# Moving weight-sum copies, ring loads, pieces and turned rows of a two-layer decoder kernel

### What is the reference?

```python
D_MODEL, SEQ, D_FF, N_EXPERTS, TOP_K = 1024, 256, 3584, 8, 2

def swiglu(h, w_gate, w_up, w_down):
    return (jax.nn.silu(h @ w_gate) * (h @ w_up)) @ w_down

# reference(), with the loop over the two layers written out
h = x
h = h + gated_deltanet(rms_norm(h, a_norm[0]), a_w_in[0], ...)      # chunks of 64, 8 heads
h = h + swiglu(rms_norm(h, ffn_norm[0]), dense_w_gate[0], dense_w_up[0], dense_w_down[0])
k_sh, v_sh = shared_kv(h, kv_norm, kv_w, k_norm)
h = h + sliding_window_attention(rms_norm(h, b_norm[0]), k_sh, v_sh, ...)
h = h + moe_swiglu(rms_norm(h, ffn_norm[1]), moe_router[0], moe_w_gate[0], moe_w_up[0], moe_w_down[0])
return h
```

### Which lines change?

The turns of a pair come after other blocks, and their splits one step earlier in the order of ScalarE and VectorE. The second half of the first copies for the sums, and the adds, are issued later on GpSimd's queue. The third ring unit of the dense layer goes to a slot that is not in use and no longer waits for the output projection. The pieces of the plain pair are made two at a time.

```diff
--- before.py
+++ after.py
@@ -127,8 +127,8 @@
 
     s = pair_at(p, "up")
     if p in PLAIN:
-        return [s + 2, s + 3, s + 5, s + 6]
-    return [s + 5, s + 7, s + 8, s + 9]
+        return [s + 2, s + 4, s + 6, s + 8]
+    return [s + 5, s + 8, s + 10, s + 12] if p < PAIRS else [s + 5, s + 7, s + 8, s + 9]
 
 
 def silus_before(p):
@@ -162,7 +162,7 @@
     n = m // 2
     if n == NB // 2 - 1:
         return 0, m % 2
-    return DSLOTS[n if n < SHORT else (n - SHORT) % 6], m % 2
+    return DSLOTS[n if n < 6 else (n - SHORT) % 6], m % 2
 
 
 def block_uses(m):
@@ -702,7 +702,9 @@
                         sp.wait_ge(proj_mm, 16)
                     elif m < 6:
                         sp.wait_ge(vn_mm, 2)
-                    elif m < NB - 2 and block_before(m) < 0:
+                    elif m < 8:
+                        sp.wait_ge(o_mm, 4)
+                    elif m < 12:
                         sp.wait_ge(wo_mm, 4)
                     elif m < NB - 2:
                         sp.wait_ge(d_used, block_before(m) + 1)
@@ -808,7 +810,6 @@
             pool.wait_ge(cst_rest, 16)
             landed(pool, 1)
             sums_start(0, [0, 1])
-            landed(pool, 2)
             def proj_low(f):
 
                 pool.wait_ge(p_wh, nth(f) + 1)
@@ -819,7 +820,6 @@
                 last.then_inc(p_wl, 1)
 
             proj_low(6)
-            sums_start(0, [2, 3])
             for g in range(4):
                 level_mask(1, g)
             for g in range(4):
@@ -829,13 +829,14 @@
                 for g in range(4):
                     level_mask(lv, g)
                 if lv == 3:
-                    sums_add(0, 0)
+                    sums_start(0, [2, 3])
                 if lv == 4:
                     for g in range(4):
                         pool.tensor_tensor(X[2][:, 4 * g:4 * g + 4, :], X[2][:, 4 * g:4 * g + 4, :],
                                            C("up_incl").unsqueeze(1).to_broadcast([P, 4, P]), ALU.mult
                                            ).then_inc(cm_ready, 1)
-                    sums_add(0, 1)
+                    sums_add(0, 0)
+            sums_add(0, 1)
             landed(pool, 7)
             pool.wait_ge(sums_done, 16 * SUMS)
             sums_start(1, range(4))
@@ -846,8 +847,9 @@
             pool.wait_ge(pow_out, powers[0])
             pool.dma_start(ROUTER, moe_router[0].rearrange("(k p) n -> p k n", p=P)).then_inc(rt_in, 16)
             power(sm(193, 1))
-            sums_add(1, 2)
-            sums_add(1, 3)
+            for qd in (2, 3):
+                pool.wait_ge(d_used, pair_at(1, "up") + 2 * (qd - 2))
+                sums_add(1, qd)
             pool.dma_start(rows_dram.ap()[S:S + P, :], c_zero).then_inc(rows_out, 16)
 
             def both_parts(qd):
@@ -1412,6 +1414,7 @@
                 hidden_turns(m + 3)
                 pe.wait_ge(part_v, 4 * qd + 1)
                 product(m + 4, B_BANK, mixed(2))
+                hidden_turns(m + 4)
                 pe.wait_ge(first_out, 2 * qd + 2)
                 product(m + 5, C_BANK, mixed(3))
                 hidden_turns(m + 5)
@@ -2161,7 +2164,7 @@
                     act.activation(SUMH, SRAW.rearrange("p o (k q) -> p o k q", q=P), ACT.Copy).then_inc(dx_high, 1)
                 for p in range(1, PAIRS + 1):
                     for g, after in enumerate(turns_after(p)):
-                        if m == after + 5:
+                        if m == after + 4:
                             hidden_high(2 * p - 1 + g // 2, g % 2)
                 for qd in range(QUADS):
                     s = quad_at(qd)
@@ -2175,7 +2178,7 @@
                                 quad_silu(qd, i)
                 for p in PLAIN:
                     for i in range(4):
-                        if m == pair_at(p, "gate") + 5 + i:
+                        if m == pair_at(p, "gate") + 5 + i // 2 * 2:
                             plain_silu(p, i // 2, i % 2)
                 if m < NB:
                     dense_high(m)
@@ -2902,7 +2905,7 @@
                         fourth_sum(qd)
                 for p in PLAIN:
                     for i in range(4):
-                        if m == pair_at(p, "up") + 5 + i:
+                        if m == pair_at(p, "up") + 5 + i // 2 * 2:
                             plain_hidden(p, i // 2, i % 2)
                 if m < NB:
                     dense_low(m)
```

### What does the profiler show before the change?

The page is one execution under the profiler, slowest core; times in us unless marked ns, Lnnn a source line. Parts: engine busy times, 40 slices in busy tenths (PEclk is TensorE's granted clock), DMA queues, the critical chain, the costliest instruction groups (busy, mean ns, idle before and its releaser), DMA issues.

```text
span 1501.0 us, 20262 instructions
## 1 busy us (share of the span) xinstructions
PE 1472.6 (98%) x7852; PEld 1229.2 (82%) x7852; DVE 1252.3 (83%) x1091; ACT 976.9 (65%) x873; POOL 154.6 (10%) x103
## 2 busy tenths in 40 slices
PE   9999999898999999999999999999999999999998
PEld 7899987787887788888888888888888888888886
DVE  5977766788978789889889898898898988988985
ACT  4455535465556567777777687776777677767673
POOL 0480120011212000000000000000000000000000
PEclk9999999999999999999999999999999999999999
DMA  8568779565462399999999999999999999999990
GB/s 281 169 174 220 282 141 374 174 235 187 158 240 96 152 348 393 397 381 395 396 382 393 391 374 380 385 369 380 382 383 369 391 382 361 392 383 359 395 362 30
DMA packets 195561, 466.58 MB, mean 311 GB/s; under 512 B 6060, under 2 KB 6352, under 8 KB 195499
## 3 DMA queue, kind: packets, MB, share of 16 engines
q1 hardware_dynamic: 184656, 434.31, 77.7%
q0 software_dynamic: 10352, 30.98, 8.2%
q10 hardware_dynamic: 490, 0.42, 0.1%
HBM read 458.86 MB, written 24.67 MB: 322 GB/s over the span
## 4 chain that ended last, share of the span: by engine, by line
PE 87%; issue 5%; DMA 3%; DVE 2%; POOL 2%; ACT 1%; SPq 0%; DVEq 0%; POOLq 0%; ACTq 0%
PE bank L1803 14%; PE bank L1805 14%; PE bank L1804 14%; PE bank L1788 7%; PE bank L1790 7%; PE bank L1789 7%; PE bank L935 4%; PE bank L1022 2%; DMA ring<-in_a_w_in 2%; PE bank L1026 1%; PE bank L1027 1%; PE bank L1028 1%; PE bank L1496 1%; POOL xbuf L865 1%; DMA ring<-in_dense_w_gate 1%
## 5 line engine op out<-in xcount | busy, mean ns | idle before, releaser
L3099 DVE TENSOR_TENSOR ring_r<-ring,buf_r 128x2048 fp32r<-128x2048 f32 x336 | 751.4, 2285 | 28.0 <-ACT buf_r L2301 28.0
L2301 ACT ACTIVATE buf_r<-ring 128x2048 fp32r<-128x2048 f32 x336 | 629.3, 1914 | 51.3 <-PE bank L1790 43.4
L1803 PE MATMUL bank<-ring_r,buf_r 128*128 128x512 f32 x896 | 354.8, 396 | 0.3 <-DVE buf_r L3219 0.3
L1805 PE MATMUL bank<-buf_r,buf_r 128*128 128x512 f32 x896 | 349.9, 390 | 0.0
L1804 PE MATMUL bank<-buf_r,buf_r 128*128 128x512 f32 x896 | 349.2, 390 | 0.0
L1805 PEld LDWEIGHTS bank<-buf_r,buf_r 128*128 128x128 f32 x896 | 168.2, 188 | 35.8
L1804 PEld LDWEIGHTS bank<-buf_r,buf_r 128*128 128x128 f32 x896 | 168.6, 188 | 33.4
L1803 PEld LDWEIGHTS bank<-ring_r,buf_r 128*128 128x128 f32 x896 | 168.5, 188 | 33.5 <-DVE buf_r L3219 0.4
L1788 PE MATMUL bank<-ring_r,buf_r 128*128 128x512 f32 x440 | 173.0, 393 | 0.1
L1790 PE MATMUL bank<-buf_r,buf_r 128*128 128x512 f32 x440 | 171.6, 390 | 0.0
L1789 PE MATMUL bank<-buf_r,buf_r 128*128 128x512 f32 x440 | 171.3, 389 | 0.0
(11 more groups left out here) (411 smaller groups left out, 2037.2 us busy)
## 6 DMA issues: line engine op xcount, KB each, us to landing
ring<-in_moe_w_gate SPq DMA_DIRECT2D x56, 2048.0 KB, 10.1
ring<-in_moe_w_up SPq DMA_DIRECT2D x56, 2048.0 KB, 10.6
ring<-in_moe_w_down SPq DMA_DIRECT2D x56, 2048.0 KB, 10.4
ring<-in_a_w_in SPq DMA_DIRECT2D x8, 2048.0 KB, 9.9
ring<-in_dense_w_down SPq DMA_DIRECT2D x14, 1024.0 KB, 5.2
ring<-in_dense_w_gate SPq DMA_DIRECT2D x12, 1024.0 KB, 12.6
ring<-in_dense_w_up SPq DMA_DIRECT2D x12, 1024.0 KB, 7.2
weight_sums<-in_dense_w_gate POOLq DMA_DIRECT2D x8, 1024.0 KB, 8.7
```

The lines of the kernel that those rows point to most:

```text
L1803: pe.matmul(o, xh, low[:, c], start=k == 0, stop=False)
L1805: ins = pe.matmul(o, xh, high[:, c], start=False, stop=k == KT - 1)
L2301: act.activation(HB[m % NHB], half_words(m, U_MOE), ACT.Copy).then_inc(m_wh, 1)
L3099: dve.tensor_tensor(half_low(m, U_MOE), half_words(m, U_MOE), HB[m % NHB], ALU.subtract).then_inc(m_wl, 1)
```

### What were the times without the change?

| what | value |
|---|---|
| three runs | 1501.05, 1503.91, 1504.5 us |
| profiled execution: its own time, its span | 1502.78 us, 1501.0 us |
| PE (TensorE matmul) busy | 1472.6 us, 98% |
| DVE (VectorE) busy | 1252.3 us, 83% |
| ACT (ScalarE) busy | 976.9 us, 65% |
| POOL (GpSimd) busy | 154.6 us, 10% |
| granted TensorE clock, mean | 0.996 |

### Did it help?

Run time went up by 1.1%.

The changed kernel takes 1518.63 us, the median of four runs (1517.6 to 1520.89). The kernel before takes 1503.12 us over its four. The ratio is 1.0106 with a 95% interval of 1.0089 to 1.0124: slower by about 1%. The forecast was 1491 us, 13 us under the 1503.91 us of the first three runs.

The account below looks back on a forecast made before the run. TensorE was taken to bound the first 450 us, so idle removed there arrives at the end. Waits of 3 + 4.7 + 7.4 us and 1.5 of clock, less 3, were given as 13 us: 1491 us, range 1484 to 1501.

Parts of the forecast that it names:

- 4.7 us of gain: At 230 to 240 us: TensorE's 2.8 us idle and 1.9 us lost to its lower clock would both go.
- take off 3 us: Estimated deduction of 3 us from the gain, for waits that the new order of splits and turns opens.
- The ring: At 230 to 240 us: the 15.73 us gate-piece load starts earlier in an unused slot; with later adds, 4.7 us.
- The adds: At 230 to 240 us: accumulating adds that meet the gate-piece load wait for later blocks; with its new slot, 4.7 us.
- The turns: Turns wait 3.8 us for GpSimd's hidden pieces, 3.6 us for VectorE's; moved later: 7.4 us, plus 1.5 us of clock.
- the 2.4 us idle at 280 us: At 280 to 290 us: idle at a product of the first quad, not at a turn; left in place.
- The first copies: At 70 to 80 us: copies beside a 14.26 us weight load move behind the level-3 masks; 3 of 3.8 us gained.
- The other side that was named: First-sum adds delay GpSimd's powers; TensorE could wait 15 us or more, about 1508 us; slower by over 0.3%: chance 0.08.

### Why was the prediction wrong?

**The main cause.** Weights reach the dense layer as blocks of 1 MB, numbered in the order in which TensorE uses them, through a ring of slots that are filled again when their block has been used. The change gave blocks 6 to 11 unused slots, and so made the loads of blocks 17, 18 and 19 late; and it started the accumulating adds of the second weight sums at the same moment, so that these loads ran slowly. Together they opened a stall of TensorE of 33.5 us at 264 us, and about 2 us more were lost behind it at half clock. With the old slots alone put back the kernel took 1481.87 us, 1.3% under the kernel before (ratio 0.9868), and the stall was gone; the changed kernel took 1518.63 us. With the adds alone put back it took 1502.11 us and the stall was 17.7 us. Without the new slots there is no stall; late adds double it.

**The step that failed.** The prediction booked 4.7 us of gain for moving the adds to later blocks and the slow gate load into an unused slot, and put the price of both at nothing. That price was about 35.5 us: 33.5 us of wait and 2 us of slow matmuls. Two runs agree with it: the changed kernel was 15.5 us slower than the kernel before, and with the old slots put back it was 20.0 us faster, which is 35.5 us between them. The prediction did take off 3 us, but for waits that the new order of splits and turns would open. In the kernel with the old slots, which has that new order, TensorE waited for nothing of that size: its longest wait behind 200 us was 1.3 us, the rest of an old one. (The terms of the forecast add up to 13.6 us and not 13, and 1.9 of the 4.7 us are clock and not wait; neither matters here.)

**The ring: a gain, and a price that was not counted.** The gain was real. With the new slots and the adds at their old place, the 2.8 us wait at 230 us was gone, so either of the two edits closes that hole alone. But the prediction followed only the load that moves first. A ring has a fixed number of slots: six blocks that take fresh ones leave the next six to reuse the very slots just filled, each waiting for a block that is used late. The slots of the oldest blocks were then for blocks 18 to 23, and these stood behind block 17 in SyncE's one queue: blocks 18 and 19 were issued at 262 us, and at 209 and 211 us once the loads were put in the order in which slots come free. From 220 to 240 us the DMA engines were 16% busy in the changed kernel. With the same slots and the same adds, that order of loads alone took the stall from 33.5 to 15.9 us and the time to 1500.29 us. With the adds at their old place the new slots still cost 15.3 us (1502.11 against 1486.81 us).

**The adds: right where they left, unseen where they arrived.** The prediction took the accumulating adds away from the load that they had slowed (15.73 us for 1 MB at 215 us) and did not ask what they would meet at their new place. They met blocks 17 to 19. With the loads in the order in which slots come free, the 1 MB load of block 17 at 261 us took 15.57 us beside the adds and 5.18 us without them, and the stall was 15.9 or 5.5 us. At the old place the adds had been rightly sized: with the old slots, late adds took 1481.87 us and early ones 1486.81 us, 4.9 us where 4.7 were forecast. The page "DMA: Bandwidth & Descriptors" of the Trainium skill says under "Queues, rings and completion order" that each DMA engine goes round-robin, packet by packet, between the queues that have work for it. The trace agrees in so far as SyncE's load had no precedence over GpSimd's adds (15.57 against 5.18 us); the single turns were not looked at. In the profile after, the engines were full while the whole moved 263 to 268 GB/s, against 390 without the adds.

**Why the stall came so early.** TensorE was at block 12 when it stopped, and would have needed block 17's weights only later. It waited for a piece of the plain pair's hidden rows that VectorE had in its order behind two sums of weights, and those sums wait for blocks 17 to 19 to land. The kernel before has the same order on VectorE; the loads were there in time, so it cost nothing. In the changed kernel the load of block 19 landed at 287.5 us, and 9.7 us (VectorE's two sums, two splits and the piece) followed before TensorE went on at 297.3 us. This link is read from the order of instructions in the trace; a kernel with the piece ahead of the sums was not tried.

**The turns: right, and too small by a third hole.** For later transposes of the hidden rows ("turns") and their splits the prediction counted 7.4 us of waits and 1.5 us of clock, 8.9 us together. With ring and second adds as before in both, the kernel took 1498.22 us with the old turns, splits and pieces and 1486.81 us with the new ones: 11.4 us. GpSimd's part of the waits fell from 3.8 to 1.3 us and VectorE's vanished. What the prediction missed here is the 2.4 us idle at 280 us, which it left in place because it is at a product and not at a turn. It was the product that waits for the last piece of the plain pair, which VectorE ran behind a turn's split; the change moves that piece ahead, and the wait is gone.

**The first copies: right.** Taking the second pair of copies from beside the projection's weight load was forecast at 3 us. TensorE works 9.91 of the 10 us from 70 to 80 us where it worked 6.24, and this part of the change alone took the kernel to 1498.22 us beside 1501.58 us: 3.4 us, with an interval from 1.2 to 5.9 us.

**The other side that was named**, a wait of TensorE for GpSimd's powers behind the first adds, with the kernel at about 1508 us, did not come. The kernel did get slower, but from another cause. The powers ran at 150.7 us instead of 154.5 us, and no wait of TensorE there appeared. The forecast had looked for the danger in the adds of the first sums, and not in those of the second.

**The clock.** The granted clock was 0.50 from 270 us to the end of the hole, the level of 1.2 GHz, and the first ten matmuls of 512 columns behind it started about 0.43 us apart instead of 0.23. "TensorE: Matmul & The Clock Gate" of the Trainium skill, under "What's actually happening", gives 1.2 GHz to an idle array and 2.4 GHz to a busy one; the trace agrees. Ten times 0.2 us are the 2 us above: this stall cost its length, and little more.

### What carries over to other kernels?

When slots of a ring are dealt anew, write down for every block which block frees its slot and when, and check it against the order of the load queue: here the harm fell some ten blocks behind the edit, and a load whose slot is free can stand behind one whose slot is not. When a transfer is moved off one load, look up what is loaded at the place to which it goes. And look, for each load, for the first instruction that stands behind it in any engine's order, since that, and not the matmul that reads the weights, can set when it must land.

### What was not expected of the hardware?

A 1 MB load of the ring took 5.18 us alone and 15.57 us beside the accumulating adds of GpSimd's queue, three times as long. Alone it did not fill the DMA engines (share 0.64, 210 GB/s in the stretch). Several loads queued without adds filled them (share 1.03) and moved 390 GB/s. With the adds they were as full (share 1.1) and moved 254 to 268 GB/s. So, by the counting of the profile, the adds lower what all of the engines move together, and an even split of 390 GB/s, which would have left the load 195 (an estimate), doesn't explain its 15.57 us. Whether it is the accumulation or the second queue as such was not separated here.
